# Another order of the ScalarE and VectorE queues in the up-projection rounds of a fused SSD / pooling / conv-FFN trunk

## The chip, the cores and the metric

The kernel runs on one NeuronCore of a Trainium2 chip. The metric is the device time of one execution in microseconds, lower is better. A core has TensorE (PE), VectorE (DVE), ScalarE (ACT), GpSimd (POOL) and SyncE (SP), each with a queue of its own that is worked through in program order; they meet at semaphores only.

## The reference, cut to what matters

```python
for i in range(DEPTH):                       # DEPTH = 2
    h = rms_norm(x, norm_mix_pre[i])
    mix = ssd_mixer(h, ...) if i % 2 == 0 else pool_mixer(h, ...)
    x = x + rms_norm(mix, norm_mix_post[i])
    f = conv_ffn(rms_norm(x, norm_ffn_pre[i]), ...)
    x = x + rms_norm(f, norm_ffn_post[i])

def conv_ffn(u, w_up, conv_w, conv_b, w_down):
    h = u @ w_up                             # 1024 -> 5632
    h = causal_depthwise_conv(h, conv_w, conv_b)   # 3 taps
    gate, val = jnp.split(h, 2, axis=-1)
    return (jax.nn.silu(gate) * val) @ w_down      # 2816 -> 1024
```

512 tokens, D_MODEL = 1024, D_FF = 2816, everything float32. The change touches `conv_ffn`, which runs once per layer, and one step ahead of the pooling mixer.

## The kernel before, in words

Every float32 product is made of three passes: each operand is split into a high part (rounded to the matmul format) and a low part (the rest), and hi·hi, hi·lo and lo·hi are added up. A weight slab (128 x 2048 floats, 1 MB) therefore goes through DMA into `raw[n % 2]`, ScalarE's `split_hi` (line 307, `w_hi`), and VectorE's `split_lo` (line 312, `w_lo`), and only then TensorE may use it. `raw` has two buffers: an even slab's buffer is free once its `split_lo` is done, an odd slab's in the rounds below once `weights_lo_dve` has read it a second time.

The up-projection has 11 rounds `i` per layer; each brings one even slab (two gate blocks, q = 0 and 1) and one odd slab (two value blocks, q = 2 and 3). Rounds 0 and 1 multiply both directly. In rounds 2 to 10 (`SEVEN0 = 2`) the odd slab's 2 x 2 blocks go by a seven-product scheme in place of eight. The order in such a round:

- TensorE (`up_pe`, `seven_pe`): gate blocks 0 and 1 (24 matmuls of 512 columns each; wait for `lo_ready` of the even slab), then P1, P2, P4 (12 matmuls of 256 columns each; wait for the odd slab), P7 and P5 (wait for the first half of the weight sums, `ws_ready`), P6 and P3 (second half).
- GpSimd (`weights_pool`, lines 1268 to 1274): waits for the odd slab's `split_lo`, and forms the weight sums in place in `raw`; it signals `w_sum` after the second and after the fourth of four instructions.
- ScalarE: `up_tap_act` (line 560) applies the last convolution tap and the bias of a block into `tmp[q]`; for q = 0 it waits until both gate-times-value products of the round before are done (`u_ready`), as they read `tmp`. `weights_hi_act` (line 1281) makes the high parts of the weight sums in two halves. `up_silu_act` (line 1339) needs the block's VectorE taps. `first_seven_act` (line 1294) copies P1. `split_hi` of the odd slab also waits until all blocks of the round before are multiplied.
- VectorE: `up_taps_dve` (line 569) adds the two other taps, from `bank` (PSUM) for q = 0 and 1, from `val` (SBUF) for q = 2 and 3; `weights_lo_dve` (line 1287); `split_lo` of the next round's even slab; `sevens_dve` (lines 1301 to 1308, four instructions, the last signals `c_ready`) puts the seven products together in `val`; `split_lo` of the next odd slab; `up_mul_dve` (line 1381) multiplies silu(gate) by value into `gated`.

`down_hi_act` / `down_lo_dve` (lines 1419, 1423) split two rows blocks of `gated` for the down-projection (`down_pe`, `first_rows`, `next_rows`, `last_rows`, matmuls on line 1075): the pair 0 is split while the up rounds still run, the others one per down slab. `last_rows` works on the last two down slabs together, and waits in its middle for `lo_ready` of the last slab and for the last `dn_lo`. `pool_weights_dve` (line 1468) scales the pooling mixer's weights in `raw`; ScalarE's `split_hi` of that slab waits for it. SyncE issues the slab loads in slab order, so that a load that waits holds up those behind it.

All of these orders are written out by hand in the program; nothing reorders them.

Of the kernel before, what the change touches and what calls it, by code (L numbers as in the profile page):

```python
# [16 lines left out]
def hybrid_trunk(nc, x, ssd_w_in, ssd_conv_w, ssd_conv_b, ssd_dt_bias, ssd_a_log, ssd_d, ssd_norm_w,  # L17
# [30 lines left out]
    DOWN_SLABS = FB // 2  # L48
# [37 lines left out]
    for name, src in par_sources:  # L86
        row, done, n = ROWS[name], 0, src.shape[0]
# [5 lines left out]
    with ExitStack() as ctx:  # L93
# [108 lines left out]
        blk_done, dt_mm, z_done = sem("blk_done"), sem("dt_mm"), sem("z_done")  # L202
# [71 lines left out]
        SEVEN0 = 2  # L274
# [28 lines left out]
        def split_hi(act, n, freed=None):  # L303
            act.wait_ge(slab_in[n % 2], 16 * (n // 2 + 1))
            if freed is not None:
                act.wait_ge(*freed)
            act.activation(w_parts(n)[0][:], raw[n % 2][:], ACT.Copy).then_inc(hi_ready, 1)  # L307

        def split_lo(dve, n):
            dve.wait_ge(hi_ready, n + 1)  # L310
            hi, lo = w_parts(n)
            dve.tensor_tensor(lo[:], raw[n % 2][:], hi[:].bitcast(F32), ALU.subtract).then_inc(lo_ready, 1)  # L312
# [963 lines left out]
        def weights_hi_act(act, l, i):  # L1276
            n, t = S_UP[l] + 2 * i + 1, SEVENS * l + i - SEVEN0
            act.wait_ge(blk_done, CB + 2 * FB * l + 4 * i + 2)
            for j, part in enumerate((FIRST_PART, LAST_PART)):
                act.wait_ge(w_sum, 2 * t + j + 1)  # L1280
                act.activation(w_hi[1 - w_slot(n)][:, part], raw[n % 2][:, part], ACT.Copy).then_inc(ws_hi_ready, 1)
# [44 lines left out]
        def up_tap_act(act, l, i, q):  # L1326
            s, j = q // 2, q % 2
            if s == 1 and i >= SEVEN0:
                act.wait_ge(c_ready, SEVENS * l + i - SEVEN0 + 1)
            else:  # L1330
                act.wait_ge(blk_done, CB + 2 * FB * l + q + 1 + 4 * i)
            act.wait_ge(u_ready, 1 + FB * l + 2 * i)
            blk = s * FB + j + 2 * i
            last_tap(act, q, up_source(i, q), col("ffn_w", (l * FFN_TAPS + FFN_TAPS - 1) * 2 * FB + blk),
                     col("ffn_b", l * 2 * FB + blk))

        def up_silu_act(act, l, i, j):
            act.wait_ge(conv_done, CONV0[l] + j + 1 + 4 * i)
            act.activation(tmp[:, j, :], tmp[:, j, :], ACT.Silu).then_inc(gate_silu, 1)

        def up_act(act, l, i):
            n = S_UP[l] + 2 * i
            base = CB + 2 * FB * l + 4 * i
            if i < SEVEN0:
                for s in range(2):
                    if i:
                        split_hi(act, n + s + 1, (f_done, 4) if l == 0 and i == 1 and s == 0 else (blk_done, base + 2 * s))
                    for j in range(2):
                        up_tap_act(act, l, i, 2 * s + j)
                    if s == 0:  # L1350
                        for j in range(2):
                            up_silu_act(act, l, i, j)
                    if i == SEVEN0 - 1:
                        combos_hi_act(act, l, range(2 * s, 2 * s + 2))
                return
            split_hi(act, n + 1, (blk_done, base))
            if i > SEVEN0:
                for j in range(2):
                    up_tap_act(act, l, i - 1, 2 + j)
            up_tap_act(act, l, i, 0)  # L1360
            weights_hi_act(act, l, i)
            up_tap_act(act, l, i, 1)
            up_silu_act(act, l, i, 0)
            split_hi(act, n + 2, (blk_done, base + 3))
            first_seven_act(act, l, i)
            up_silu_act(act, l, i, 1)
            if i == SEVEN0 + 2:
                down_hi_act(act, l, 0)
            if i == UP_SLABS // 2 - 1:
                for j in range(2):  # L1370
                    up_tap_act(act, l, i, 2 + j)

        def up_taps_dve(dve, l, i, q):
            blk = (q // 2) * FB + q % 2 + 2 * i
            other_taps(dve, CONV0[l] + q + 4 * i, PART0[l] + q + 4 * i, q, up_source(i, q),
                       [col("ffn_w", (l * FFN_TAPS + t) * 2 * FB + blk) for t in reversed(range(FFN_TAPS - 1))])
# [6 lines left out]
        def up_dve(dve, l, i):  # L1383
            n = S_UP[l] + 2 * i
            if i < SEVEN0:
                for s in range(2):
                    if i:
                        split_lo(dve, n + s + 1)
                    for j in range(2):
                        up_taps_dve(dve, l, i, 2 * s + j)  # L1390
                    if s == 0 and i == SEVEN0 - 1:
                        combos_lo_dve(dve, l, range(2))
                for j in range(2):
                    up_mul_dve(dve, l, i, j)
                if i == SEVEN0 - 1:
                    combos_lo_dve(dve, l, range(2, 4))
                    split_lo(dve, n + 3)
                return
            if i == SEVEN0 + 3:
                down_lo_dve(dve, l, 0)  # L1400
            up_taps_dve(dve, l, i, 0)
            weights_lo_dve(dve, l, i)
            up_taps_dve(dve, l, i, 1)
            split_lo(dve, n + 2)
            sevens_dve(dve, l, i)
            if i < UP_SLABS // 2 - 1:
                split_lo(dve, n + 3)
            for j in range(2):
                up_taps_dve(dve, l, i, 2 + j)
            for j in range(2):  # L1410
                up_mul_dve(dve, l, i, j)

        def down_hi_act(act, l, s):
            act.wait_ge(u_ready, 1 + FB * l + 2 * s + 2)
            if s == 1:
                act.wait_ge(blk_done, CB + 2 * FB * (l + 1))
            if s >= 2:
                act.wait_ge(rows_used, 6 + 9 * l + s - 1)
            act.activation(dn_hi[s % 2][:, :, :], gated[:, 2 * s:2 * s + 2, :], ACT.Copy).then_inc(dn_hi_ready, 1)  # L1419
# [43 lines left out]
        def pool_weights_dve(dve):  # L1463
            dve.wait_ge(slab_in[S_POOL % 2], 16 * (S_POOL // 2 + 1))
            dve.wait_ge(second_in, 48)
            w = by_group(raw[S_POOL % 2])
            scale = pool_scale_b[:, :].rearrange("p (g n) -> p g n", g=G).unsqueeze(2).to_broadcast([P, G, 2, HALF])
            dve.tensor_tensor(w, w, scale, ALU.mult).then_inc(pool_scaled, 1)
# [313 lines left out]
        def _(dve):  # L1782
# [80 lines left out]
            for s in range(1, DOWN_SLABS - 1):  # L1863
                down_lo_dve(dve, 0, s)
                split_lo(dve, S_DOWN[0] + s)
            pool_weights_dve(dve)
            down_lo_dve(dve, 0, DOWN_SLABS - 1)
            split_lo(dve, S_DOWN[0] + DOWN_SLABS - 1)
            split_lo(dve, S_POOL)

# [61 lines left out]
```

## Time and profile before

| what | value |
|---|---|
| median of 3 runs | 1150.7 us (1150.42 to 1152.26) |
| the profiled execution, its own time | 1152.26 us |
| span of the profiled execution | 1150.5 us |
| mean granted TensorE clock | 0.998 |
| TensorE matmul busy | 1122.4 us (98%) |
| VectorE busy | 863.5 us (75%) |
| ScalarE busy | 564.6 us (49%) |
| GpSimd busy | 212.7 us (18%) |
| rounds 2 to 10 of the up-projection, layer 0 | about 439 to 629 us of the span, some 22.05 us each |
| rounds 2 to 10 of the up-projection, layer 1 | about 832 to 1025 us of the span |

The profiled execution is the slowest of the three: 1.6 us above the median, and its own time is 1.8 us above its span. Busy times are sums of durations; consecutive instructions of one engine overlap by a few hundredths of a microsecond, so the distance between two starts is often a little less than the duration. In the timelines "[0.91 <-ACT tmp L560]" means that the engine sat idle 0.91 us before the instruction and that ScalarE's line 560 ended the wait.

### The profile page before, as it was taken

The page shows a single profiled execution, that of the slowest core. Times are in us where ns is not written, and L with a number is a line of the kernel's source. Part 1 is how long each engine was busy: PE and PEld are TensorE (multiplying, and loading weights), DVE is VectorE, ACT ScalarE, POOL GpSimd, SP SyncE. Part 2 cuts the span into 40 slices and gives each one's busy share as a digit, 9 for nine tenths or more (in the row PEclk, how much of TensorE's full clock was granted, in tenths as well). Part 3 has the DMA queues.
Part 4 walks back from the last instruction along what each step waited for, and adds up shares of the span by engine and source line. Part 5 has one row for each costly group of instructions (what it writes and reads, how often), then busy time and mean ns, then how long its engine had stood idle before and what let it go on. Part 6 is the DMA issues. An engine that isn't in the chain of part 4 may idle for free.

```text
span 1150.5 us, 15389 instructions
## 1 busy us (share of the span) xinstructions
PE 1122.4 (98%) x6378; PEld 971.1 (84%) x6378; DVE 863.5 (75%) x919; ACT 564.6 (49%) x650; POOL 212.7 (18%) x185
## 2 busy tenths in 40 slices
PE   8999999999999999999999999999999999999998
PEld 7888888888888988888888888899888888888886
DVE  6878889999754787898988432697978998893234
ACT  5677676767524544354354322574444435432223
POOL 6000000000100263322422000005432242220000
PEclk9999999999999999999999999999999999999999
DMA  8244343433133222223224323412223322423321
GB/s 271 75 142 157 124 133 118 141 121 121 51 128 126 74 89 95 74 99 122 73 77 143 111 75 122 151 38 74 92 74 116 105 74 79 141 74 111 109 73 73
DMA packets 85413, 122.07 MB, mean 106 GB/s; under 512 B 4215, under 2 KB 71391, under 8 KB 85344
## 3 DMA queue, kind: packets, MB, share of 16 engines
q1 hardware_dynamic: 85162, 121.02, 31.5%
q8 instruction: 50, 0.82, 0.3%
q14 instruction: 19, 0.16, 0.0%
q10 hardware_dynamic: 182, 0.07, 0.0%
HBM read 118.92 MB, written 2.16 MB: 105 GB/s over the span
## 4 chain that ended last, share of the span: by engine, by line
PE 62%; DVE 20%; issue 6%; DMA 6%; ACT 5%; POOL 1%; DVEq 0%; SPq 0%; ACTq 0%; POOLq 0%
PE bank L1075 27%; DVE tmp L569 9%; PE bank L342 7%; PE bank L344 7%; PE bank L343 7%; PE bank L550 6%; DVE w_lo L312 5%; DMA raw<-in_ffn_w_up 5%; ACT w_hi L307 3%; DVE w_lo L1287 3%; DVE gated L1381 2%; PE bank L836 1%; ACT tmp L560 1%; PE bank L827 1%; PE bank L788 1%
## 5 line engine op out<-in xcount | busy, mean ns | idle before, releaser
L342 PE MATMUL bank<-h_hi,w_hi 128*128 128x512 f32 (+1 forms) x856 | 314.5, 367 | 2.2 <-DVE w_lo L312 1.9
L344 PE MATMUL bank<-h_hi,w_lo 128*128 128x512 f32 (+1 forms) x856 | 310.9, 363 | 0.0
L343 PE MATMUL bank<-h_lo,w_hi 128*128 128x512 f32 (+1 forms) x856 | 310.7, 363 | 0.0
L312 DVE TENSOR_TENSOR w_lo<-raw,w_hi 128x2048 fp32r<-128x2048 f32 x90 | 210.8, 2343 | 19.8 <-ACT w_hi L307 18.7
L307 ACT ACTIVATE w_hi<-raw 128x2048 fp32r<-128x2048 f32 x90 | 171.6, 1907 | 48.0 <-DMA raw<-in_ffn_w_up 40.5
L342 PEld LDWEIGHTS bank<-h_hi,w_hi 128*128 128x128 f32 x856 | 161.8, 189 | 28.9 <-DVE w_lo L312 4.1
L344 PEld LDWEIGHTS bank<-h_hi,w_lo 128*128 128x128 f32 x856 | 161.6, 189 | 25.9
L343 PEld LDWEIGHTS bank<-h_lo,w_hi 128*128 128x128 f32 x856 | 161.9, 189 | 24.2
L560 ACT ACTIVATE tmp<-bank,par 128x512 f32<-128x512 f32 x76 | 58.2, 772 | 209.0 <-DVE gated L1381 155.6
L569 DVE SCALAR_TENSOR_TENSOR tmp<-bank,par,tmp 128x511 f32<-128x511 f32 (+1 forms) x176 | 130.6, 747 | 38.7 <-ACT tmp L560 35.0
L1075 PE MATMUL bank<-w_hi,dn_hi 128*128 128x512 f32 x348 | 107.5, 390 | 0.2 <-DVE w_lo L312 0.2
L1075 PE MATMUL bank<-w_lo,dn_hi 128*128 128x512 f32 x348 | 107.3, 389 | 0.0
L1075 PE MATMUL bank<-w_hi,dn_lo 128*128 128x512 f32 x348 | 107.2, 389 | 0.0
L1423 DVE TENSOR_TENSOR dn_lo<-gated,dn_hi 128x1024 fp32r<-128x1024 f32 x22 | 26.9, 1223 | 105.1 <-ACT dn_hi L1419 105.1
L342 PE MATMUL bank<-t_hi,w_hi 128*128 128x256 f32 x288 | 84.3, 293 | 16.7 <-DVE w_lo L1287 16.4
L569 DVE SCALAR_TENSOR_TENSOR tmp<-val,par,tmp 128x511 f32<-128x511 f32 x72 | 98.1, 1382 | 3.0 <-ACT tmp L560 1.8
L1419 ACT ACTIVATE dn_hi<-gated 128x1024 fp32r<-128x1024 f32 x22 | 23.3, 1057 | 137.7 <-PE bank L1075 137.7
L343 PE MATMUL bank<-t_lo,w_hi 128*128 128x256 f32 x288 | 82.2, 285 | 0.0
L344 PE MATMUL bank<-t_hi,w_lo 128*128 128x256 f32 x288 | 82.1, 285 | 0.0
L1075 PEld LDWEIGHTS bank<-w_hi,dn_lo 128*128 128x128 f32 x348 | 65.3, 188 | 13.7
L1075 PEld LDWEIGHTS bank<-w_hi,dn_hi 128*128 128x128 f32 x348 | 65.0, 188 | 14.1 <-DVE w_lo L312 1.0
L1075 PEld LDWEIGHTS bank<-w_lo,dn_hi 128*128 128x128 f32 x348 | 65.3, 188 | 13.6
(228 smaller groups left out, 1725.8 us busy)
## 6 DMA issues: line engine op xcount, KB each, us to landing
raw<-in_ffn_w_up SPq DMA_DIRECT2D x44, 1024.0 KB, 5.0
raw<-in_ffn_w_down SPq DMA_DIRECT2D x22, 1024.0 KB, 4.9
raw<-in_ssd_w_in SPq DMA_DIRECT2D x19, 1024.0 KB, 5.2
decay<-ac_dram SPq DMA_DIRECT2D x16, 512.0 KB, 5.1
raw<-in_ssd_w_out SPq DMA_DIRECT2D x8, 1024.0 KB, 4.9
from_start<-ac_dram SPq DMA_DIRECT2D x32, 128.0 KB, 4.4
xres<-in_x SPq DMA_DIRECT2D x4, 512.0 KB, 5.7
result<-xres SPq DMA_DIRECT2D x3, 512.0 KB, 2.6
```

Of the source, the lines that this page charges most:

```text
L307: act.activation(w_parts(n)[0][:], raw[n % 2][:], ACT.Copy).then_inc(hi_ready, 1)
L312: dve.tensor_tensor(lo[:], raw[n % 2][:], hi[:].bitcast(F32), ALU.subtract).then_inc(lo_ready, 1)
L342: pe.matmul(dst, wh, xh, start=first, stop=False, **kw)
L343: pe.matmul(dst, wh, xl, start=False, stop=False, **kw)
L344: return pe.matmul(dst, wl, xh, start=False, stop=last, **kw)
L550: mm = pe.matmul(bank[:, 2 * s + j, ts], w[:, k, j * P:(j + 1) * P], x[:, k, ts], start=turn == 0 and k == 0, stop=turn == 2 and k == DB - 1)
L560: act.activation(tmp[:, slot, :], source, ACT.Identity, bias=b, scale=w).then_inc(conv_tap, 1)
L569: dve.scalar_tensor_tensor(tmp[:, slot, back:], source[:, 0:T - back], w, tmp[:, slot, back:], ALU.mult, ALU.add).then_inc(conv_part if j ...
L1075: mm = pe.matmul(bank[:, 2 * c + j, :], x[:, cs(c)], w[:, k, j * T:(j + 1) * T], start=start, stop=stop)
L1287: dve.tensor_tensor(w_lo[1 - w_slot(n)][:, part], raw[n % 2][:, part], w_hi[1 - w_slot(n)][:, part].bitcast(F32), ALU.subtract).then_inc(w ...
L1419: act.activation(dn_hi[s % 2][:, :, :], gated[:, 2 * s:2 * s + 2, :], ACT.Copy).then_inc(dn_hi_ready, 1)
L1423: dve.tensor_tensor(dn_lo[s % 2][:, :, :], gated[:, 2 * s:2 * s + 2, :], dn_hi[s % 2][:, :, :].bitcast(F32), ALU.subtract).then_inc(dn_rea ...
```

## The change

The order of calls in three places is changed; no instruction is added or removed. In rounds 2 to 10, ScalarE does the two value taps of the round before ahead of the odd slab's `split_hi`; it does silu of gate block 0 before the weight sums' high parts, and silu of gate block 1 before the next even slab's `split_hi` (it was behind it and behind the copy of P1); the first `down_hi_act` moves to the middle of round 4, its `down_lo_dve` from the head of round 5 into round 4. VectorE does the value taps before the `split_lo` of the next odd slab. At the end of layer 0's down-projection, the last `down_lo_dve` goes ahead of `pool_weights_dve`.

```diff
--- before.py
+++ after.py
@@ -1353,19 +1353,19 @@
                     if i == SEVEN0 - 1:
                         combos_hi_act(act, l, range(2 * s, 2 * s + 2))
                 return
-            split_hi(act, n + 1, (blk_done, base))
             if i > SEVEN0:
                 for j in range(2):
                     up_tap_act(act, l, i - 1, 2 + j)
+            split_hi(act, n + 1, (blk_done, base))
             up_tap_act(act, l, i, 0)
+            up_silu_act(act, l, i, 0)
+            if i == SEVEN0 + 2:
+                down_hi_act(act, l, 0)
             weights_hi_act(act, l, i)
             up_tap_act(act, l, i, 1)
-            up_silu_act(act, l, i, 0)
+            up_silu_act(act, l, i, 1)
             split_hi(act, n + 2, (blk_done, base + 3))
             first_seven_act(act, l, i)
-            up_silu_act(act, l, i, 1)
-            if i == SEVEN0 + 2:
-                down_hi_act(act, l, 0)
             if i == UP_SLABS // 2 - 1:
                 for j in range(2):
                     up_tap_act(act, l, i, 2 + j)
@@ -1396,17 +1396,17 @@
                     combos_lo_dve(dve, l, range(2, 4))
                     split_lo(dve, n + 3)
                 return
-            if i == SEVEN0 + 3:
+            up_taps_dve(dve, l, i, 0)
+            if i == SEVEN0 + 2:
                 down_lo_dve(dve, l, 0)
-            up_taps_dve(dve, l, i, 0)
             weights_lo_dve(dve, l, i)
             up_taps_dve(dve, l, i, 1)
             split_lo(dve, n + 2)
             sevens_dve(dve, l, i)
+            for j in range(2):
+                up_taps_dve(dve, l, i, 2 + j)
             if i < UP_SLABS // 2 - 1:
                 split_lo(dve, n + 3)
-            for j in range(2):
-                up_taps_dve(dve, l, i, 2 + j)
             for j in range(2):
                 up_mul_dve(dve, l, i, j)
 
@@ -1863,8 +1863,8 @@
             for s in range(1, DOWN_SLABS - 1):
                 down_lo_dve(dve, 0, s)
                 split_lo(dve, S_DOWN[0] + s)
+            down_lo_dve(dve, 0, DOWN_SLABS - 1)
             pool_weights_dve(dve)
-            down_lo_dve(dve, 0, DOWN_SLABS - 1)
             split_lo(dve, S_DOWN[0] + DOWN_SLABS - 1)
             split_lo(dve, S_POOL)
```

## Rows read from the trace of the kernel before

**Rows 1.** The page, part 1: busy time, share of the span, instructions of each engine.

```profile
PE 1122.4 (98%) x6378; PEld 971.1 (84%) x6378; DVE 863.5 (75%) x919; ACT 564.6 (49%) x650; POOL 212.7 (18%) x185
```

**Rows 2.** Waits of TensorE: waited for, us in total, times, longest.

```profile
PE bank L342 <- DVE w_lo L1287: 16.4, 18, 2.0
```

**Rows 3.** Windows, one up round of layer 0: length, then busy time by engine.

```profile
585.46:607.49 22.03, 21.23 (x134) 19.13 (x133) 20.08 (x18) 9.99 (x12) 6.58 (x4) 1.00 0.30 99
```

**Rows 4.** Timeline of VectorE in that round: start, duration in all, instruction, count.

```profile
587.41 2.29 DVE L312 TENSOR_TENSOR w_lo<-raw,w_hi 128x2048 fp32r<-128x2048 f32 x1
589.62 5.83 DVE L569 SCALAR_TENSOR_TENSOR tmp<-val,par,tmp 128x511 f32<-128x511 f32 x4
595.37 2.37 DVE L1381 TENSOR_TENSOR gated<-tmp 128x512 f32<-128x512 f32 x2
598.65 1.53 DVE L569 SCALAR_TENSOR_TENSOR tmp<-bank,par,tmp 128x511 f32<-128x511 f32 x2 [0.91 <-ACT tmp L560]
600.11 2.35 DVE L1287 TENSOR_TENSOR w_lo<-raw,w_hi 128x1024 fp32r<-128x1024 f32 x2
602.37 1.53 DVE L569 SCALAR_TENSOR_TENSOR tmp<-bank,par,tmp 128x511 f32<-128x511 f32 x2
```

**Rows 5.** Timeline of ScalarE in that round.

```profile
597.84 0.78 ACT L560 ACTIVATE tmp<-bank,par 128x512 f32<-128x512 f32 x1 [8.95 <-DVE gated L1381]
598.52 2.00 ACT L1281 ACTIVATE w_hi<-raw 128x1024 fp32r<-128x1024 f32 x2
601.07 0.62 ACT L1339 ACTIVATE tmp<-tmp 128x512 f32<-128x512 f32 x1
601.59 1.91 ACT L307 ACTIVATE w_hi<-raw 128x2048 fp32r<-128x2048 f32 x1
607.49 1.92 ACT L307 ACTIVATE w_hi<-raw 128x2048 fp32r<-128x2048 f32 x1 [2.92 <-DMA raw<-in_ffn_w_up]
```

**Rows 6.** Timelines of GpSimd, one row of VectorE between them.

```profile
407.00 2.42 POOL L1221 TENSOR_TENSOR t_new<-t_new,h_lo 128x1024 f32<-128x1024 f32 x1
407.15 2.97 DVE L569 SCALAR_TENSOR_TENSOR tmp<-bank,par,tmp 128x511 f32<-128x511 f32 x4 [2.70 <-ACT tmp L560]
439.25 1.30 POOL L1268 TENSOR_TENSOR raw<-raw 128x512 f32<-128x512 f32 x1 [5.77 <-DVE w_lo L312]
589.78 1.73 POOL L1268 TENSOR_TENSOR raw<-raw 128x512 f32<-128x512 f32 x1 [15.22 <-DVE w_lo L312]
```

**Rows 7.** Timeline of VectorE, last up round of layer 0.

```profile
632.29 2.98 DVE L569 SCALAR_TENSOR_TENSOR tmp<-val,par,tmp 128x511 f32<-128x511 f32 x4 [0.88 <-ACT tmp L560]
635.19 1.28 DVE L1381 TENSOR_TENSOR gated<-tmp 128x512 f32<-128x512 f32 x2
```

**Rows 8.** Timeline of VectorE, first seven-product round of layers 0 and 1.

```profile
447.79 1.53 DVE L569 SCALAR_TENSOR_TENSOR tmp<-bank,par,tmp 128x511 f32<-128x511 f32 x2
451.86 0.68 DVE L1301 TENSOR_TENSOR val<-val,bank 128x512 f32<-128x512 f32 x1
453.75 0.69 DVE L1308 TENSOR_TENSOR val<-val,bank 128x512 f32<-128x512 f32 x1
...
846.95 0.69 DVE L1308 TENSOR_TENSOR val<-val,bank 128x512 f32<-128x512 f32 x1
```

**Rows 9.** The chain that ended last: start, length, work.

```profile
629.43 87.08 PE bank L1075 x384
1025.17 117.23 PE bank L1075 x516
```

**Rows 10.** Timelines of VectorE, ScalarE and TensorE, end of the down-projection of layer 0.

```profile
727.34 2.29 DVE L1468 TENSOR_TENSOR raw<-raw,pool_scale_b 128x2048 f32<-128x2048 f32 x1 [5.56 <-DMA raw<-in_pool_w]
727.47 1.06 ACT L1419 ACTIVATE dn_hi<-gated 128x1024 fp32r<-128x1024 f32 x1 [8.01 <-PE bank L1075]
733.02 0.73 PE L1075 MATMUL bank<-w_hi,dn_hi 128*128 128x512 f32 x2 [0.21 <-DVE w_lo L312]
```

**Rows 11.** Windows, a stretch of layer 1: the granted clock is 0.66.

```profile
885.00:890.00 5.00, 4.92 (x28) 4.92 (x29) 4.76 (x5) 4.05 (x5) 0.00 (x0) 0.66 0.52 174
```

## The prediction

> **What bounds the kernel now.** I read the page first: TensorE is busy for 98% of the span [rows 1]. Its list of waits says what is left to gain: 16.4 us in 18 waits, one for each round 2 to 10 of the two layers, all of one kind, for `weights_lo` of the seven-product scheme [rows 2]. The window of one such round shows 22.03 us of length against 21.23 us of matmuls and 20.08 us of VectorE, so that VectorE has under 2 us to give [rows 3]. The timelines of that round then show a loop, and each round is as long as this loop. The second `weights_lo` ends at 602.46 (600.11 + 2.35), the load into the buffer that it frees lets ScalarE start `split_hi` at 607.49, so 5.03; `split_hi` 1.92; `split_lo` to the next start 2.21 (589.62 - 587.41); the four value taps 5.75; the products and the hand-over to ScalarE 2.47; block 0's tap until VectorE goes on 0.81; block 0's taps 1.46; `weights_lo` 2.35 [rows 4, 5]. The sum is 22.00. The reader is to see that this loop passes through VectorE and the load, not TensorE.
>
> In the loop the value taps cost 5.75, while in round 10, where GpSimd has no sums to make, the same four cost 2.90 (635.19 - 632.29), and the two products 1.28 in place of 2.37 [rows 4, 7]. GpSimd starts 0.16 us behind the first tap, and its first instruction lasts 1.73 where it lasts 1.30 without VectorE taps from SBUF beside it; taps whose source is PSUM run beside GpSimd at 2.97 for four, undisturbed [rows 6]. So two operands in SBUF collide with GpSimd.
>
> **The change, part by part.**
>
> *Value taps ahead of the odd slab's splits.* GpSimd waits for `split_lo`, which now follows the taps: they lose the collision, 2.85 us, and the load (5.03 behind `weights_lo`) is off the loop. The collision does not vanish: GpSimd now starts when the products start. Of the two, I take one as held, as in the old round: 2.37 the pair.
>
> *Silu ahead of `weights_hi` and of the even slab's `split_hi`.* This is the part that costs. ScalarE waits in program order, so behind each silu now queue instructions for which VectorE waits. Before, `weights_hi` was made while VectorE did block 0's taps, and the even slab's `split_hi` while it did `weights_lo` and block 1's taps. Now both begin only after taps and silu, and VectorE is idle. The new loop goes from the end of line 1308 (call it C, the signal `c_ready`) to the next C:
>
> - tap of block 2 on ScalarE until VectorE goes on, 0.88; four value taps, 2.90 [rows 7]
> - `split_lo` of the odd slab, 2.21; its `split_hi` ran beside the taps (two ScalarE taps of 0.78 and 1.92, less than 3.78)
> - products, 2.37; block 0's tap on ScalarE with its hand-overs, 0.91, then its taps on VectorE, 1.53 [rows 4]
> - silu 0, 0.52 (601.59 - 601.07); first half of `weights_hi`, 1.05 (the pair takes 2.00, they overlap by about 0.1) [rows 5]
> - both `weights_lo`, 2.26; block 1's taps, 1.53 [rows 4]
> - silu 1, 0.52; `split_hi` of the even slab, 1.91 [rows 5]
> - its `split_lo`, 2.21 [rows 4]; the four combining instructions, 2.58 (454.44 - 451.86) [rows 8]
> - four more hand-overs at 0.04, 0.17: the rows have 0.03 (598.62 to 598.65) and 0.10 (597.74 to 597.84) [rows 4, 5]
>
> The sum is 23.55 against 22.03: 1.5 us more per round. TensorE is not in this loop: its blocks 0 and 1 start with `lo_ready` at C + 21.1, its first summed product waits until the first `weights_lo` is done at C + 13.6, and the last one ends at C + 19.5 (four products, 5.8), 1.6 us before the next even slab is ready. So its one stall of 0.9 per round becomes two, some 0.9 and 1.6. What is late next is the even slab, on VectorE.
>
> GpSimd's sums: it starts at C + 6.15 and needs 1.73 and then 1.3 to 1.4 each if alone, so it is done at C + 12.0, before the second `weights_hi` (C + 12.3). With all four at the old pace, 6.58 busy and the gaps, it is C + 13.0 and `weights_lo` slips by 0.55 [rows 3, 6]. I take 0, since VectorE then has a PSUM source or nothing.
>
> *`down_hi` and `down_lo` in round 4.* `down_hi` now stands between silu 0 and `weights_hi`, 1.06 less overlap, and `down_lo` 0.15 more than the `weights_hi` half beside it: 1.1 once per layer. Down slab 1 is as ready as before: C of round 10 plus 8.4 for it, while its predecessor takes 10.9.
>
> *Edges.* In round 2 silu 0 is free, GpSimd is awaited anyhow. Behind block 1's taps (449.32) come 0.04 + 0.52 + 1.91 + 0.04 + 2.21 + 2.58: C at 456.6, before it was 454.44; 2.2 later, the same in layer 1 [rows 8]. Then seven loops to C of round 9 and 21.10 more to the down-projection's start: 456.6 + 7 x 23.55 + 1.1 + 21.1 = 643.7, against 629.43, so +14.2 in layer 0 [rows 8, 9]. Layer 1: 847.64 + 2.2 + 164.85 + 1.1 + 21.1 = 1036.9 against 1025.17, +11.7. It is less since that layer took 177.5 from C to down where layer 0 took 175.0: in it lies a stretch at a granted clock of 0.66 [rows 11], and the new loop has room for that.
>
> *The last `down_lo` ahead of `pool_weights`.* `dn_hi` is there at 728.53, the pool weights landed at 727.34, so `pool_weights` had filled a gap of VectorE. In the new order `dn_lo` runs 728.6 to 729.7, `pool_weights` until 731.9, the slab's `split_lo` until 734.2; TensorE already waited for this one (0.21, until 733.02) and now waits until 734.25: +1.2 [rows 10].
>
> *Sum.* 14.2 + 11.7 + 1.2 = 27.1 on the profiled execution's 1152.26, 1179.4 us. That execution is 1.6 above the median of 1150.7; had I taken layer 1 without its disturbance (+14.2) on the median, I would get 1180.3, so the two agree.
>
> *Where the price is open.* The products. If none is held (1.28), the loop is 22.45; over 8 rounds in each of two layers that is 17 us less, 1162. If both are held, 17 more, 1197. I take the middle, as the old round has just this pattern: one instruction let through, the next one held. With GpSimd late (0.55) it is 9 more, 1188.
> The Trainium skill (SBUF — State Buffer, section Who interferes with whom) says that a VectorE instruction with two SBUF inputs and a GpSimd instruction that reads SBUF exclude each other for a whole instruction. By that, GpSimd waits for the first product, runs its 1.30, and the second product ends 0.2 later than in my sum, some 3 us in all, 1182. By that rule, the collision rows agree in kind: 1.73 for 1.30.
>
> **The rivals.**
>
> *TensorE becomes the bound (faster).* The loop loses 2.85 of collision and the load, the TensorE waits of 16.4 us vanish, and only the 1.2 at the pool remain: 1152.26 - 16.4 + 1.2 = 1137. For it: both savings are real, and a TensorE round without waits is 21.1. Against it: it needs silu and the split behind it to be hidden. It decides where the loop without them is taken: taking silu 0, `weights_hi`, silu 1 and `split_hi` (0.52 + 1.05 + 0.52 + 1.91, 4.0) out gives 19.5; at least 2.5 of these 4.0 must be hidden for any reach of TensorE's pace, and 1.5 for the old time. I see nothing that could run beside them on VectorE.
>
> *The collision goes away (slower, by less).* GpSimd starts too late for the products: 1162, as above.
>
> *The collision grows.* Both products held, or GpSimd late: 1188 to 1197.
>
> *The clock.* More and longer TensorE gaps; one gap of 2.0 us preceded the stretch at 0.66 [rows 2, 11]. It falls in room of 1.6 us per round; only if it came in every round and lasted twice as long would it add some 1.5 a round, 24 us, 1203.
>
> *The swap at the pool removes a wait.* Had `pool_weights` kept `dn_lo` from a TensorE that was otherwise ready, the swap would give back the 0.2 that TensorE waits there, in place of 1.2 lost: 1178. Against it: `dn_hi` comes 1.2 after the pool weights, and both instructions stand ahead of the `split_lo` that ends the wait [rows 10]. Its chance lies inside that of the forecast.
>
> **How the numbers follow.** Forecast 1179.4, chance 0.74, its own range 1173 to 1186. Collision away 0.08; collision grown 0.10; clock 0.03; TensorE-bound or anything below no change 0.05. The range of 8 in 10 reaches half-way to the first and to the late GpSimd: 1169 to 1189. This kernel's measurement tells some 0.2% (2.3 us) from no change. Faster 0.04, same 0.02, slower 0.94.
>
> **What the next profile would show.** Rounds of 23.5 us in both layers; value taps 2.9 for four and products 2.4 for two; VectorE idle for ScalarE twice a round, about 1.7 before `weights_lo` and 2.5 before the even slab's `split_lo`; no wait of ScalarE for the up load; TensorE waiting for `weights_lo` (0.9) and, new, for line 312 (1.6); the pool swap 1.2. It would be wrong if the products ran at 1.3 or 3.5, if GpSimd ended after C + 12.3, or if the rounds were at 21 us.

## The result, and the profile after

The changed kernel takes 1180.24 us (median of 4 runs, 1179.94 to 1180.51) against 1150.56 us (median of 4, 1149.63 to 1152.26): a ratio of 1.0256, 95% interval 1.0239 to 1.0274. Forecast were 1179.4 and slower. The profiled execution took 1180.18 us, its span is 1178.5.

The page, part 1, of the changed kernel; it answers to [rows 1].

```profile
PE 1129.7 (96%) x6378; PEld 973.9 (83%) x6378; DVE 820.2 (70%) x919; ACT 566.0 (48%) x650; POOL 202.9 (17%) x185
```

VectorE is busy for 820 us where it was busy for 864, and the kernel is 28 us longer: the collision with GpSimd is smaller, and waits of VectorE have taken more than its place.

Waits of TensorE in the changed kernel (waited for, us in total, times, longest).

```profile
PE bank L342 <- DVE w_lo L312: 22.7, 15, 3.1
PE bank L342 <- DVE w_lo L1287: 12.9, 18, 1.8
```

Line 312, the even slab's `split_lo`, is new in this size (it had 1.9 us in 2 waits): 22.7 us in 15 waits. One wait of 3.1 stands behind round 2 of each layer; in a usual round it is 1.36. The wait for line 1287 shrank from 16.4 [rows 2] to 12.9, 0.7 each.

ScalarE's `split_hi` on the two pages, first before and then changed (count, busy us, mean ns, then the idle time ahead of it and what ended most of that):

```profile
L307 ACT ACTIVATE w_hi<-raw 128x2048 fp32r<-128x2048 f32 x90 | 171.6, 1907 | 48.0 <-DMA raw<-in_ffn_w_up 40.5
L307 ACT ACTIVATE w_hi<-raw 128x2048 fp32r<-128x2048 f32 x90 | 171.3, 1903 | 0.9 <-DMA raw<-in_ssd_w_in 0.9
```

The 40.5 us in which ScalarE waited for loads of the up slabs are gone, so the load has left the loop, as the prediction said.

One round on VectorE, from the end of one line 1308 (599.18) to the next (622.73): 23.55 us. The second column is the duration of all instructions of the row.

```profile
600.07 2.98 DVE L569 SCALAR_TENSOR_TENSOR tmp<-val,par,tmp 128x511 f32<-128x511 f32 x4 [0.88 <-ACT tmp L560]
...
605.17 2.38 DVE L1381 TENSOR_TENSOR gated<-tmp 128x512 f32<-128x512 f32 x2
...
611.64 2.36 DVE L1287 TENSOR_TENSOR w_lo<-raw,w_hi 128x1024 fp32r<-128x1024 f32 x2 [1.65 <-ACT w_hi L1281]
613.91 1.52 DVE L569 SCALAR_TENSOR_TENSOR tmp<-bank,par,tmp 128x511 f32<-128x511 f32 x2
617.94 2.29 DVE L312 TENSOR_TENSOR w_lo<-raw,w_hi 128x2048 fp32r<-128x2048 f32 x1 [2.50 <-ACT w_hi L307]
...
622.04 0.69 DVE L1308 TENSOR_TENSOR val<-val,bank 128x512 f32<-128x512 f32 x1
```

Against [rows 4] and [rows 7] the reader is to see two things. The four value taps take 2.98, as in round 10 before, and not 5.83. And VectorE sits idle twice for ScalarE: 1.65 us before `weights_lo` and 2.50 us before the even slab's `split_lo`.

ScalarE in round 3 shows why.

```profile
467.55 0.64 ACT L1339 ACTIVATE tmp<-tmp 128x512 f32<-128x512 f32 x1 [1.60 <-DVE tmp L569]
468.10 1.99 ACT L1281 ACTIVATE w_hi<-raw 128x1024 fp32r<-128x1024 f32 x2
...
473.01 0.63 ACT L1339 ACTIVATE tmp<-tmp 128x512 f32<-128x512 f32 x1 [2.26 <-DVE tmp L569]
473.55 1.90 ACT L307 ACTIVATE w_hi<-raw 128x2048 fp32r<-128x2048 f32 x1
```

Silu 0 starts at 467.55 after an idle 1.60, silu 1 at 473.01 after an idle 2.26, both until VectorE's taps are done (line 569). `weights_hi` and `split_hi` (473.55) are queued behind them.

GpSimd in the round of VectorE's timeline above, its four instructions: the first two are each held by a product, the last two take what they need alone, 1.3 [rows 6].

```profile
605.33 1.67 POOL L1268 TENSOR_TENSOR raw<-raw 128x512 f32<-128x512 f32 x1 [17.44 <-DVE w_lo L312]
607.08 1.62 POOL L1270 TENSOR_TENSOR raw<-raw 128x512 f32<-128x512 f32 x1
608.78 1.30 POOL L1272 TENSOR_TENSOR raw<-raw 128x512 f32<-128x512 f32 x1
610.16 1.30 POOL L1274 TENSOR_TENSOR raw<-raw 128x512 f32<-128x512 f32 x1
```

ScalarE's second `weights_hi`, which needs the fourth of them, in the same round:

```profile
611.51 1.04 ACT L1281 ACTIVATE w_hi<-raw 128x1024 fp32r<-128x1024 f32 x1
```

GpSimd is done at 611.46, only 0.05 us before it is needed.

The chain that ended last, its two down-projections, against [rows 9].

```profile
643.84 98.25 PE bank L1075 x432
...
1052.82 117.51 PE bank L1075 x516
```

They start 14.4 and 27.65 us later than before (643.84 - 629.43 and 1052.82 - 1025.17). What changed at the end of layer 0's down-projection, `pool_weights` on VectorE and TensorE's first matmul after the last split, against [rows 10]:

```profile
743.27 1.23 DVE L1423 TENSOR_TENSOR dn_lo<-gated,dn_hi 128x1024 fp32r<-128x1024 f32 x1 [6.78 <-ACT dn_hi L1419]
744.41 2.28 DVE L1468 TENSOR_TENSOR raw<-raw,pool_scale_b 128x2048 f32<-128x2048 f32 x1
```

```profile
748.95 0.73 PE L1075 MATMUL bank<-w_hi,dn_hi 128*128 128x512 f32 x2 [1.43 <-DVE w_lo L312]
```

`pool_weights` starts 1.14 us after the start of `dn_lo` and not ahead of it, and TensorE waits 1.43 us where it waited 0.21.

Windows of the changed kernel: a usual round, then round 4 of layer 0 and round 4 of layer 1 (length first; third from the right the granted clock):

```profile
528.52:552.07 23.55, 21.49 (x134) 19.14 (x132) 17.37 (x18) 10.01 (x11) 5.89 (x4) 1.00 0.28 90
480.26:504.96 24.70, 21.50 (x134) 19.20 (x133) 18.51 (x20) 10.96 (x12) 5.90 (x4) 1.00 0.26 85
889.26:913.95 24.69, 22.86 (x134) 20.66 (x132) 18.50 (x19) 10.96 (x12) 5.88 (x4) 0.93 0.26 85
```

Round 4 takes 24.7 us in both layers, at a mean granted clock of 1.00 and of 0.93. The 0.93 is a mean over both levels: behind a wait of TensorE of 1.8 us the clock stood at the lower one, 1.2 GHz, for a part of that round. The loop on VectorE and ScalarE does not feel the fall.

### The profile page after: what moved, and what is told of

The parts are those of the page before. It is cut to its first block, busy times and chain, and to the rows that moved or that the text cites. A ratio compares the mean times of both kernels' runs of the same rounds, so it can differ in the third digit from the quotient of the medians.

```text
span 1178.5 us, 15389 instructions
## 1 busy us (share of the span) xinstructions
PE 1129.7 (96%) x6378; PEld 973.9 (83%) x6378; DVE 820.2 (70%) x919; ACT 566.0 (48%) x650; POOL 202.9 (17%) x185
## 3 DMA queue, kind: packets, MB, share of 16 engines
HBM read 118.92 MB, written 2.16 MB: 103 GB/s over the span
## 4 chain that ended last, share of the span: by engine, by line
PE 67%; DVE 19%; issue 7%; ACT 5%; POOL 1%; DMA 0%; DVEq 0%; ACTq 0%; SPq 0%; POOLq 0%
PE bank L1075 27%; PE bank L342 9%; PE bank L344 9%; PE bank L343 9%; DVE tmp L569 7%; PE bank L550 6%; DVE gated L1381 3%; DVE w_lo L312 3%; ACT tmp L560 2%; DVE w_lo L1287 2%; PE bank L836 1%; ACT w_hi L1281 1%; ACT w_hi L307 1%; PE bank L788 1%; PE bank L827 1%
## 5 line engine op out<-in xcount | busy, mean ns | idle before, releaser
L342 PE MATMUL bank<-h_hi,w_hi 128*128 128x512 f32 (+1 forms) x856 | 317.2, 371 | 22.9 <-DVE w_lo L312 22.7
L569 DVE SCALAR_TENSOR_TENSOR tmp<-bank,par,tmp 128x511 f32<-128x511 f32 (+1 forms) x176 | 130.6, 747 | 40.5 <-ACT tmp L560 36.9
L342 PE MATMUL bank<-t_hi,w_hi 128*128 128x256 f32 x288 | 84.0, 292 | 12.9 <-DVE w_lo L1287 12.9
L1268 POOL TENSOR_TENSOR raw<-raw 128x512 f32<-128x512 f32 x18 | 29.4, 1632 | 292.2 <-DVE w_lo L312 292.2
```

The costliest lines, as they stand in the source:

```text
L342: pe.matmul(dst, wh, xh, start=first, stop=False, **kw)
L569: dve.scalar_tensor_tensor(tmp[:, slot, back:], source[:, 0:T - back], w, tmp[:, slot, back:], ALU.mult, ALU.add).then_inc(conv_part if j ...
L1268: pool.tensor_tensor(a11, a11, a21, ALU.subtract).then_inc(w_step, 1)
```

## The experiments

All ratios are against the kernel before, run beside the kernel in question. A round is the distance between the ends of two line 1308 in the trace.

| run | what | us | ratio, 95% interval | usual round |
|---|---|---|---|---|
| before | | 1150.56 | | 22.04 |
| changed | | 1180.24 | 1.0256 (1.0239 to 1.0274) | 23.55 |
| A | value taps first, alone | 1148.63 | 0.9983 (0.9974 to 0.9993) | 22.03 |
| B | both silus ahead, alone | 1208.07 | 1.0498 (1.0483 to 1.0514) | 25.43 |
| C | changed, silu 0 back | 1186.53 | 1.0305 (1.0283 to 1.0328) | 23.34 and 24.21 |
| D | changed, silu 1 back | 1146.06 | 0.9961 (0.9947 to 0.9976) | 21.73 |
| E | pool swap alone | 1151.78 | 1.0012 (1.0003 to 1.0022) | 22.04 |
| F | changed, products ahead of the odd slab's `split_lo` | 1194.01 | 1.0377 (1.0360 to 1.0394) | 23.85 and 24.71 |
| G | A, block 1's taps ahead of the sums | 1139.97 | 0.9895 (0.9882 to 0.9909) | 21.43 |
| H | A, silu 0 ahead | 1146.93 | 0.9954 (0.9940 to 0.9967) | 21.73 |
| I | G, `down_hi` and `down_lo` in gaps of round 4 | 1137.36 | 0.9881 (0.9866 to 0.9896) | 21.43 |
| J | G, silu 1 ahead of the even slab's `split_hi` | 1140.95 | 0.9911 (0.9895 to 0.9928) | 21.43 |

**A, the value taps first.**

```diff
-            split_hi(act, n + 1, (blk_done, base))
             if i > SEVEN0:
                 for j in range(2):
                     up_tap_act(act, l, i - 1, 2 + j)
+            split_hi(act, n + 1, (blk_done, base))
...
-            if i < UP_SLABS // 2 - 1:
-                split_lo(dve, n + 3)
             for j in range(2):
                 up_taps_dve(dve, l, i, 2 + j)
+            if i < UP_SLABS // 2 - 1:
+                split_lo(dve, n + 3)
```

> The kernel before with the value taps ahead of the odd slab's splits on ScalarE and VectorE, and nothing else of the change. Loop theory (the silus placed ahead of splits make the loss, this part gains): value taps 2.9 for four, products 2.4 for two, no wait of ScalarE for the load of the up slab, C to C on VectorE 21.0 at most, so that TensorE sets the rounds at 21.1; the waits of line 342 for line 1287 shrink from 16.4 us to about 2 (round 2 of each layer keeps its own): 1136 us. Rival, the collision with GpSimd only moves from the taps to the products and GpSimd becomes late for weights_hi: rounds of 22 us and 1148 to 1152.

1148.6 us, 0.2% less than before: the rival's number, and the loop theory of the prediction missed by 13 us. The value taps are at 2.9 and the load is off the loop, and still a round takes 22.03. The place where it went is in the timelines of that run: VectorE's two `weights_lo`, GpSimd's third and fourth instruction, ScalarE's two `weights_hi`.

```profile
575.67 1.25 DVE L1287 TENSOR_TENSOR w_lo<-raw,w_hi 128x1024 fp32r<-128x1024 f32 x1
579.19 1.23 DVE L1287 TENSOR_TENSOR w_lo<-raw,w_hi 128x1024 fp32r<-128x1024 f32 x1 [2.27 <-ACT w_hi L1281]
```

```profile
574.53 1.30 POOL L1272 TENSOR_TENSOR raw<-raw 128x512 f32<-128x512 f32 x1
575.91 2.15 POOL L1274 TENSOR_TENSOR raw<-raw 128x512 f32<-128x512 f32 x1
```

```profile
574.55 1.06 ACT L1281 ACTIVATE w_hi<-raw 128x1024 fp32r<-128x1024 f32 x1 [0.37 <-POOL raw L1270]
578.10 1.06 ACT L1281 ACTIVATE w_hi<-raw 128x1024 fp32r<-128x1024 f32 x1 [2.49 <-POOL raw L1274]
```

The first `weights_lo` has both inputs in SBUF and starts at 575.67, in the last moments of GpSimd's third instruction and 0.24 before its fourth. GpSimd's fourth then takes 2.15 in place of 1.30, the second `weights_hi` waits 2.49 for it, and VectorE 2.27 for that. So a second collision gives the gain back. The rounds of before could not show it: there GpSimd was done ahead of `weights_lo`.

**B, the silus ahead, alone.**

```diff
             up_tap_act(act, l, i, 0)
+            up_silu_act(act, l, i, 0)
             weights_hi_act(act, l, i)
             up_tap_act(act, l, i, 1)
-            up_silu_act(act, l, i, 0)
+            up_silu_act(act, l, i, 1)
             split_hi(act, n + 2, (blk_done, base + 3))
             first_seven_act(act, l, i)
-            up_silu_act(act, l, i, 1)
```

> The kernel before with both silus ahead of the splits on ScalarE, and nothing else. Loop theory: the even slab's split_lo waits for block 1's taps, silu 1 and split_hi, so that C comes 8.7 after the second weights_lo; then split_lo 2.2, value taps beside GpSimd 5.8, products and hand-over 2.5, tap 0.8, taps 1.6, silu 0.5, weights_hi 1.1, weights_lo 2.3: rounds of 25.5 us, in all 29 us more per layer, 1209 us. Rival, the loop of before (through the load, 5.0) stays and takes on only silu 0 and the first weights_hi, 1.7 per round: rounds of 23.7 and 1178.

1208.1 us and rounds of 25.43: the loop theory to 1 us, the rival (23.7 and 1178) refuted. On VectorE of that run the even slab's `split_lo` (553.88) comes after 2.50 idle, and the odd slab's `split_lo` (558.58) can only follow the combining instructions; both steps of the expectation can be read off.

```profile
549.85 1.53 DVE L569 SCALAR_TENSOR_TENSOR tmp<-bank,par,tmp 128x511 f32<-128x511 f32 x2
553.88 2.29 DVE L312 TENSOR_TENSOR w_lo<-raw,w_hi 128x2048 fp32r<-128x2048 f32 x1 [2.50 <-ACT w_hi L307]
...
557.97 0.69 DVE L1308 TENSOR_TENSOR val<-val,bank 128x512 f32<-128x512 f32 x1
558.58 2.28 DVE L312 TENSOR_TENSOR w_lo<-raw,w_hi 128x2048 fp32r<-128x2048 f32 x1
```

**C, silu 0 back.**

```diff
             up_tap_act(act, l, i, 0)
-            up_silu_act(act, l, i, 0)
             if i == SEVEN0 + 2:
                 down_hi_act(act, l, 0)
             weights_hi_act(act, l, i)
             up_tap_act(act, l, i, 1)
+            up_silu_act(act, l, i, 0)
             up_silu_act(act, l, i, 1)
```

> The changed kernel with silu 0 back behind weights_hi and block 1's tap. Loop theory: silu 0 and the first weights_hi leave the loop (1.6), but then the second weights_hi waits for GpSimd, done at C + 12.0, and the second weights_lo ends at C + 14.3 in place of C + 14.6: rounds of 23.15, 0.4 less each, 1173 to 1175 us. Rival, the parts are additive and the full 1.6 per round comes back: 1154.

Both theories said faster than the changed kernel, and it is 6 us slower (1181.83 to 1187.85 over its runs): taking silu 0 and the `weights_hi` behind it, 1.6 of the sum, out of the loop gives nothing back. The round has two lengths. VectorE's first and second `weights_lo` of one round:

```profile
562.70 1.25 DVE L1287 TENSOR_TENSOR w_lo<-raw,w_hi 128x1024 fp32r<-128x1024 f32 x1
...
566.22 1.22 DVE L1287 TENSOR_TENSOR w_lo<-raw,w_hi 128x1024 fp32r<-128x1024 f32 x1 [2.27 <-ACT w_hi L1281]
```

GpSimd's fourth instruction in that round and in the next one:

```profile
562.94 2.15 POOL L1274 TENSOR_TENSOR raw<-raw 128x512 f32<-128x512 f32 x1
...
587.14 1.29 POOL L1274 TENSOR_TENSOR raw<-raw 128x512 f32<-128x512 f32 x1
```

And the windows of the two rounds (length first; third from the right the granted clock):

```profile
551.97:576.18 24.21, 21.24 (x132) 19.10 (x131) 17.40 (x18) 10.12 (x11) 6.75 (x4) 0.98 0.27 88
576.18:599.52 23.34, 22.87 (x136) 20.31 (x135) 18.07 (x18) 10.11 (x11) 5.88 (x4) 0.95 0.28 89
```

The first of them, 24.21 long, has the collision: the fourth GpSimd instruction takes 2.15. The second `weights_lo` then ends 15.47 us behind C (566.22 + 1.22 - 551.97), where in the changed kernel the pair ends at 14.82 (611.64 + 2.36 - 599.18); this 0.65 is the difference of the rounds, 24.21 to 23.55. The second round has a lower clock (0.95), and there ScalarE waited 1.16 us for TensorE's block before `weights_hi`. VectorE's two `weights_lo` of that round, merged:

```profile
587.67 3.12 DVE L1287 TENSOR_TENSOR w_lo<-raw,w_hi 128x1024 fp32r<-128x1024 f32 x2 [0.68 <-ACT w_hi L1281]
```

The first of them starts at 587.67, 0.53 behind GpSimd's fourth instruction and not ahead of it. So VectorE is the one that is held (3.12 for the pair, where [rows 4] has 2.35), GpSimd takes its 1.29, and the round took 23.34, near the 23.15 that had been expected of all. A slower TensorE went with a shorter round. All 16 rounds of this trace agree: five of 23.34 or 23.35 have a granted clock of 0.95 and one of 23.61 has 0.93, while the ten of 24.20 to 24.22 have 0.98 or 1.00. That the clock is the cause is read from this order of events, and no run tried it by itself.

**D, silu 1 back.**

```diff
             up_tap_act(act, l, i, 1)
-            up_silu_act(act, l, i, 1)
             split_hi(act, n + 2, (blk_done, base + 3))
             first_seven_act(act, l, i)
+            up_silu_act(act, l, i, 1)
```

> The changed kernel with silu 1 back behind the even slab's split_hi and the copy of P1. Loop theory: the even slab's split_hi runs beside weights_lo and block 1's taps, VectorE no longer waits for it, and TensorE, stalled 0.3 for weights_lo, sets rounds of 21.4: 1143 us, faster than the kernel before although silu 0 stays ahead. Rival, silu 0 and silu 1 cost the same and each gives back half of the loss (1.5 per round): 1165.

1146.1 us, so this one line costs 34 us and stands for the whole loss: 1.8 in each usual round (23.55 - 21.73), 29 us in the sixteen rounds behind round 2, and 2.5 in round 2 of each layer. The theory's round of 21.4 was 0.3 too short; its 1143 was 3 too low. On VectorE block 1's taps and the even slab's `split_lo` now follow each other without a gap:

```profile
556.94 1.53 DVE L569 SCALAR_TENSOR_TENSOR tmp<-bank,par,tmp 128x511 f32<-128x511 f32 x2
558.38 2.28 DVE L312 TENSOR_TENSOR w_lo<-raw,w_hi 128x2048 fp32r<-128x2048 f32 x1
```

**E, the pool swap alone.**

```diff
-            pool_weights_dve(dve)
             down_lo_dve(dve, 0, DOWN_SLABS - 1)
+            pool_weights_dve(dve)
```

> The kernel before with the last down_lo of layer 0 ahead of pool_weights, and nothing else. Loop theory: TensorE's wait in the middle of the last down slabs grows from 0.2 to 1.4 us, 1.2 us in all: 1151.8 (ratio 1.001). Rival, the swap takes a wait away: 0.2 less.

1151.78 against 1149.93, a ratio of 1.0012 (1.0003 to 1.0022); in its trace the wait on line 1075 is 1.43 us, as in the changed kernel. The time alone is near what can be told from no change, the wait in the trace is not.

**F, the products first.**

```diff
-            if i < UP_SLABS // 2 - 1:
-                split_lo(dve, n + 3)
             for j in range(2):
                 up_mul_dve(dve, l, i, j)
+            if i < UP_SLABS // 2 - 1:
+                split_lo(dve, n + 3)
```

> The changed kernel with the two gate-times-value products ahead of the odd slab's split_lo on VectorE, so that GpSimd starts behind them. The products run at 1.3 for two in both theories. Loop theory: the collision (1.1) and the hand-over to ScalarE (0.9) leave VectorE's chain, but GpSimd starts 1.2 later and is waited for: weights_hi begins at C + 10.0, the second one at C + 12.7, rounds of 23.8, 1184 us. Rival, the collision of the products and their hand-over are a true part of the loss: 2.0 less per round, 1148.

1194.0 us, against 1184 by the loop theory and 1148 by the rival. Six of the sixteen rounds take 23.85, near the 23.8 worked out, but the other ten take 24.7. In eight of these the first `weights_lo` starts just ahead of GpSimd's fourth instruction once more, and holds it; in round 4 of each layer `down_lo` does. One of the eight:

```profile
638.24 1.27 DVE L1287 TENSOR_TENSOR w_lo<-raw,w_hi 128x1024 fp32r<-128x1024 f32 x1 [2.49 <-ACT w_hi L1281]
638.51 2.15 POOL L1274 TENSOR_TENSOR raw<-raw 128x512 f32<-128x512 f32 x1
```

The products ran at 1.29 the pair and nothing was won by it: GpSimd started later, and its start matters more. The rival is refuted, and the loop theory was 10 us short for the collision that it left out.

**G, the collision of A taken away.** The theory that A, C and F left: VectorE may not touch two SBUF tensors while GpSimd's sums are on ScalarE's and VectorE's path. Block 1's taps read PSUM, so they go there.

```diff
             up_tap_act(act, l, i, 0)
-            weights_hi_act(act, l, i)
             up_tap_act(act, l, i, 1)
+            weights_hi_act(act, l, i)
...
             up_taps_dve(dve, l, i, 0)
-            weights_lo_dve(dve, l, i)
             up_taps_dve(dve, l, i, 1)
+            weights_lo_dve(dve, l, i)
```

> The run with the value taps first, and block 1's taps ahead of the weight sums on both engines (tap 1 ahead of weights_hi on ScalarE, taps 1 ahead of weights_lo on VectorE). New theory: in the run with the value taps first, the first weights_lo begins while GpSimd is between its third and fourth instruction, the fourth is held for 0.85 (2.15 in place of 1.30), the second weights_hi waits for it, and that puts the round at 22.0. Here taps 1 (a PSUM source, 1.5) stand in that place: GpSimd done at C + 12.1 with a fourth instruction of 1.30, the first weights_lo at C + 12.3, no idle VectorE, and TensorE sets rounds of 21.1: 1135 us. Rival, GpSimd is late whatever stands beside it, since it starts behind the odd slab's split_lo: rounds stay at 22.0 and 1148.6.

1139.97 us, about 9 less than A. VectorE's `weights_lo` and even slab's `split_lo`, and GpSimd's fourth instruction:

```profile
552.99 2.46 DVE L1287 TENSOR_TENSOR w_lo<-raw,w_hi 128x1024 fp32r<-128x1024 f32 x2
556.54 2.29 DVE L312 TENSOR_TENSOR w_lo<-raw,w_hi 128x2048 fp32r<-128x2048 f32 x1 [1.10 <-ACT w_hi L307]
```

```profile
551.79 1.30 POOL L1274 TENSOR_TENSOR raw<-raw 128x512 f32<-128x512 f32 x1
```

GpSimd's fourth takes 1.30, and VectorE has 1.10 us to spare. The round is 21.43, not 21.1, since TensorE still waits for the first sum; and round 5 is 22.68. On TensorE of that run, the last product ahead of the sums and the first one behind:

```profile
553.77 0.28 PE L344 MATMUL bank<-t_hi,w_lo 128*128 128x256 f32 x1
554.25 0.39 PE L342 MATMUL bank<-t_hi,w_hi 128*128 128x256 f32 x1 [0.20 <-DVE w_lo L1287]
```

These two start 0.48 apart, where the matmuls of 256 columns before them start 0.12 apart, so the wait costs 0.36, and the round without it is 21.07. In D the same two start 0.78 apart, which leaves 21.73 - 0.66 = 21.07 as well.

**H, silu 0 ahead, on A.**

```diff
             up_tap_act(act, l, i, 0)
+            up_silu_act(act, l, i, 0)
             weights_hi_act(act, l, i)
             up_tap_act(act, l, i, 1)
-            up_silu_act(act, l, i, 0)
```

> The run with the value taps first, and silu 0 ahead of weights_hi, nothing else of the change. New theory: silu 0 delays the first weights_lo to C + 12.5, past GpSimd's fourth instruction, which then takes 1.30, so that silu 0 ahead is no loss but a gain of 0.3 per round: rounds of 21.73 as in the run with silu 1 back, and without its pool swap (1.2) and its down_hi and down_lo in round 4 (1.0 per layer) 1143 us. Rival, the old account of silu 0 (1.6 more in the loop wherever it stands): rounds of 23.6 and over 1170.

Rounds of 21.73 in place of A's 22.03: silu 0 ahead gains 0.3 per round by coming in the way, and the old account of it is refuted. The total missed by 4 us, and the cause is one round: round 5 takes 24.46. There `down_lo` stands at the head, beside GpSimd:

```profile
506.12 2.31 DVE L1423 TENSOR_TENSOR dn_lo<-gated,dn_hi 128x1024 fp32r<-128x1024 f32 x1
```

```profile
507.43 2.16 POOL L1272 TENSOR_TENSOR raw<-raw 128x512 f32<-128x512 f32 x1
```

`down_lo` takes 2.31 in place of 1.22, and holds GpSimd's third instruction (2.16). In the changed kernel and in D it is in round 4, behind GpSimd's work, for 1.15. So that move of the change is worth 1.6 us per layer once the value taps go first: round 5 is 2.73 over the usual 21.73 here, round 4 of D 1.12 over it (22.85).

**I, down_hi and down_lo in gaps, on G.**

```diff
             split_hi(act, n + 1, (blk_done, base))
+            if i == SEVEN0 + 2:
+                down_hi_act(act, l, 0)
             up_tap_act(act, l, i, 0)
...
             up_silu_act(act, l, i, 1)
-            if i == SEVEN0 + 2:
-                down_hi_act(act, l, 0)
...
-            if i == SEVEN0 + 3:
-                down_lo_dve(dve, l, 0)
             up_taps_dve(dve, l, i, 0)
             up_taps_dve(dve, l, i, 1)
             weights_lo_dve(dve, l, i)
+            if i == SEVEN0 + 2:
+                down_lo_dve(dve, l, 0)
             split_lo(dve, n + 2)
```

> The run with taps 1 ahead of the sums, and the first down_hi in ScalarE's idle time ahead of tap 0 of round 4, its down_lo behind weights_lo of round 4, where VectorE has 1.1 us of idle time. In the run without it down_lo stands at the head of round 5, beside GpSimd, and that round takes 22.7 in place of 21.4. Theory of the collision: round 5 comes down to 21.4, round 4 takes 21.5 to 21.6, in all 2.3 less, 1137.6 us. Rival, the 1.2 us is VectorE's work itself and comes with it: no change, 1140.

1137.36 us, a ratio of 0.9881 (0.9866 to 0.9896), 43 us less than the changed kernel and the lowest of all. Its interval overlaps that of G, 0.9895 (0.9882 to 0.9909), so it is the rounds that decide against the rival (no change, 1140): all are 21.41 to 21.44, rounds 4 and 5 too, and `down_lo` has its 1.22:

```profile
489.91 1.22 DVE L1423 TENSOR_TENSOR dn_lo<-gated,dn_hi 128x1024 fp32r<-128x1024 f32 x1
```

**J, silu 1 ahead, where it needs no wait, on G.**

```diff
             up_silu_act(act, l, i, 0)
+            up_silu_act(act, l, i, 1)
             split_hi(act, n + 2, (blk_done, base + 3))
             first_seven_act(act, l, i)
-            up_silu_act(act, l, i, 1)
```

> The run with taps 1 ahead of the sums, and silu 1 ahead of the even slab's split_hi, as in the changed kernel. Theory: the price of silu 1 there (2.1 a round) is the wait for block 1's taps, not silu; here the taps end 1.8 us before the second weights_hi, silu 1 takes 0.5 of ScalarE's time and VectorE's split_lo has 0.7 to spare before it must wait for TensorE: rounds of 21.4 and no change, 1140 us. Rival, silu ahead of a split costs its 0.5 per round at least: rounds of 21.9, 1148.

Rounds of 21.43 and 1140.95 us; G, timed at another time, had 1139.97, and the intervals of the two ratios overlap. The same line that costs 34 us in the changed kernel costs nothing here that could be measured. What was paid for is the wait in front of it, not silu.

## Why the prediction was right, and the step that missed

- *What bounds the kernel.* The loop of before goes through `weights_lo`, the load, the splits and the value taps, and its sum, 22.00, is the round. ScalarE's 40.5 us of waits for up loads bear out the load's place in it. B keeps the held value taps (5.83 for four), but not the load: there the odd slab's `split_lo` follows line 1308 at once, and the loop is the one through both silus, worked out at 1209 and measured at 1208.1.
- *Value taps.* 2.9 for four and products at 2.4 for two: 2.98 and 2.38. Right.
- *The new loop.* 23.55 per round, measured 23.54 to 23.56; TensorE's two waits per round at 0.9 and 1.6, measured 0.7 and 1.36; VectorE's two waits at 1.7 and 2.5, measured 1.65 and 2.50. Right for the whole; what each part of it is worth is another matter, below.
- *`down_hi` and `down_lo`.* 1.1 once per layer, measured 1.15 (24.70 - 23.55). Right.
- *Edges and sum.* Layer 0 14.2, measured 14.4; layer 1 and pool swap 11.7 + 1.2, measured 13.2 (27.65 - 14.4); the pool swap itself 1.2, measured 1.2 (1.43 - 0.21), and alone in E. The sum of 27.1 against 27.9 (1180.18 - 1152.26).
- *GpSimd done before the second `weights_hi`.* It is, by the trace: fourth instruction 1.30, no wait of line 1281 for GpSimd. But the room was 0.05 us and not the 0.3 of the forecast (C + 12.0 against C + 12.3), since the second product held GpSimd's second instruction to 1.62 where 1.3 to 1.4 was summed. That this cost nothing is luck in part.
- *The products.* 2.38 the pair, the value taken. It was taken from the pattern of the old round, not derived. The Trainium skill (SBUF — State Buffer, section Who interferes with whom) has a VectorE instruction with two SBUF inputs and a GpSimd one that reads SBUF exclude each other for a whole instruction. From that rule 0.2 more per round was worked out, some 2.6 the pair; the measurement decides, and it is 2.38. In kind the rule is borne out, here and in A: each instruction waits while the other's runs, only that the wait ends a little before the other's reported end (0.13 to 0.16 us, worked out in the last section).
- *The step that missed* is the account of silu 0: "This is the part that costs." In the changed kernel's own chain silu 0 and the `weights_hi` behind it are there with their durations, but without them there is no 1.6 to win. The first `weights_lo` then comes at C + 10.7, just ahead of GpSimd's fourth instruction, and the hold of 0.85 and what follows take all of it and more: the run C is 6 us slower, and A gains 2 us where 14 were expected from it. All of the loss is silu 1's, 34 us by D. The prediction asked of GpSimd only when it is done, not what stands beside it if the silus are taken away. The forecast itself did not need the split between the two silus, so its number is right in spite of this step.
- *The first rival.* It asked for at least 2.5 of 4.0 us to be hidden. The changed order hides none of them. D hides silu 1 and the `split_hi` behind it again (0.52 + 1.91), beside `weights_lo` and block 1's taps, and its round is 21.73, so the condition was put well.
- *The clock.* The rival had a chance of 0.03. Falls came (0.93 over round 4 of layer 1), and were covered by TensorE's room, as the prediction had it.

What stays open: TensorE's own round of 21.1, and that D's and G's rounds stand above it by their waits for line 1287, come from the starts in the traces; no run took these waits away. That a fall of the clock shortens rounds of C is read from its trace too.

## What to carry to other kernels

In a queue worked in order, ask of each instruction moved forward what it waits for, and who needs what is now behind it: a silu of 0.5 us put ahead of a weight split cost 1.8 us per round by its wait (D), and nothing where the wait was over (J). Where two engines collide by the kind of their operands, draw both timelines for the new order and look at what stands beside each instruction, also for the versions one compares with in thought: a removed delay can push an instruction into a collision. And when a move takes work off the loop, read the next loop before counting the gain.

## What the runs showed of the hardware

VectorE instructions with two SBUF inputs and GpSimd's on SBUF hold each other instruction by instruction: GpSimd's 1.30 became 2.15 behind a `weights_lo` that began 0.24 us before it (A), and four of VectorE's taps from SBUF took 5.83 beside GpSimd and 2.98 without it [rows 4, 7]. In the rounds looked at, taps with a PSUM source were not held (2.97 for four beside GpSimd [rows 6]), and neither was GpSimd beside them (1.30).

When the wait ends can be worked out, if an instruction takes its time alone once it is let through. In A, GpSimd's fourth instruction ends at 578.06, so it was let through at 576.76 (578.06 - 1.30), 0.16 before the `weights_lo` in its way ends (575.67 + 1.25 = 576.92). In the changed kernel the first of GpSimd's instructions ends at 607.00 and the second product at 607.55 (605.17 + 2.38), so this product was let through at 606.87 (0.68 alone), 0.13 before. Each change of turns thus comes a little before the end that the profile reports.

Unexpected was that a lower granted clock (0.95 over a round of run C) went with a round of 23.34 in place of 24.21: TensorE's late block made VectorE's instruction the second of the two to start, so that it was held and GpSimd, on which more depended, was not.
